# One load queue in the order of use, norms first in the program, and projection banks out of order, in the opening of a hybrid decoder layer

## What was changed

There are four parts. The first loads (x chunks 1 to 6 and the weights v0, pb0, pv1, px00) go to the GpSimd queue in one sequence, `w12w345w6w`, where w is the next weight slab and a digit an x chunk; pb0 now stands ahead of pv1. Slot 5 of the weight slots serves at first as a seventh x buffer, and chunk 7 takes the buffer of chunk 0; the slot returns to the weights after norm 6. The rope tables and the second part of the constants move to the GpSimd queue behind chunk 7 and pk0, and the first `xm` loads wait for chunk 7. The scaling in the norm of an odd chunk goes from ScalarE to VectorE. All eight norms stand ahead of the projections in the program, and one more step of the first SSD group (`group0[6]`) stands in the opening. In the scheduler any of the first 8 waiting tiles of class A, or of the first 3 of class C, may take a bank.

```diff
+BEGIN = "w12w345w6w"
+WINDOW = {"A": 8, "B": 1, "C": 3, "L": 1, "T": 1, "Y": 1}
...
         def room(v):
             k = self.vclass[v]
-            if line[k][head[k]] != v:
+            if v not in line[k][:WINDOW[k]]:
                 return None
...
-    for what in ("pv1", "pb0", "px00", "pk0", "pk1", "px01", "pk2", "pv2", "pb1", "px10", "pk3", "pv3", "px11"):
+    for what in ("pb0", "pv1", "px00", "pk0", "pk1", "px01", "pk2", "pv2", "pb1", "px10", "pk3", "pv3", "px11"):
...
-    def load_x(c, src, buf):
-        return dma("sp", buf, src[c * 128:(c + 1) * 128, :])
-
-    xl = [load_x(0, xp, xst[0])]
-    feed(2)
+    def load_x(c, src, buf, q="sp", after=()):
+        return dma(q, buf, src[c * 128:(c + 1) * 128, :], after)
+
+    freeq.pop()
+    xst.append(at(slotpos[5], [2048], F32))
+    xst.append(xst[0])
+    load_x(0, xp, xst[0])
     dma("sp", CST[:, 0:C_SMALL], cst[:, 0:C_SMALL])
-    for c in range(1, 6):
-        xl.append(load_x(c, xp, xst[c]))
+    for s in BEGIN:
+        if s == "w":
+            feed(1)
+        else:
+            load_x(int(s), xp, xst[int(s)], "pool")
...
-        if c % 2:
-            act(xb[c % 2], xs_, AF.Copy, scale=ss)
-        else:
-            ts(xb[c % 2], xs_, ss, None, ALU.mult)
-        if c + 6 < 8:
-            xl.append(load_x(c + 6, xp, xs_))
-        if c < 4:
-            feed(1, [xl[c]])
-        if c == 2:
-            dma("sp", p_cos.rearrange("p a b -> p (a b)"), rope_p[:, 0, :])
-            dma("sp", p_sin.rearrange("p a b -> p (a b)"), rope_p[:, 1, :])
-            dma("sp", CST[:, C_SMALL:C_END], cst[:, C_SMALL:C_END])
+        ts(xb[c % 2], xs_, ss, None, ALU.mult)
+        if c == 0:
+            last.append(load_x(7, xp, xs_, "pool"))
+            feed(1)
+        if c == 6:
+            freeq.append(5)
+            feed(1)
+        if c == 1:
+            dma("pool", CST[:, C_SMALL:C_END], cst[:, C_SMALL:C_END])
+            dma("pool", p_cos.rearrange("p a b -> p (a b)"), rope_p[:, 0, :])
+            dma("pool", p_sin.rearrange("p a b -> p (a b)"), rope_p[:, 1, :])
         if c == 4 or c == 5:
-            load_x(c - 4, xm, xs_)
+            load_x(c - 4, xm, xs_, "sp", last)
...
     for c in range(8):
         norm_p(c)
+    for c in range(8):
         if c % 2 == 1:
             v0[c // 2]()
             v1[c // 2]()
         if c == 3:
             group0[0]()
             group0[3]()
+            group0[6]()
```

More of the change, by code:

```diff
@@ L177, in schedule @@
             line.setdefault(self.vclass[v], []).append(v)
-        head = {k: 0 for k in line}
         used = {k: 0 for k in line}
@@ L192, in room @@
             for x in line:
-                if x != k and used[x] < RESERVE[x] and head[x] < len(line[x]):
-                    if self.vops[line[x][head[x]]][0] < last:
+                if x != k and used[x] < RESERVE[x] and line[x]:
+                    if self.vops[line[x][0]][0] < last:
                         hold += RESERVE[x] - used[x]
@@ L306, in schedule @@
                 cls = self.vclass[v]
-                head[cls] += 1
+                line[cls].remove(v)
                 used[cls] += self.vbanks[v]
@@ L720, in transpose16 @@
                wv[:, half * 8:half * 8 + 8].unsqueeze(2).to_broadcast([128, 8, 128]), ALU.mult)
+    last = []
     def norm_p(c):
         ss = SS[:, ssr(), 0:1]
-        xs_ = xst[c % 6]
+        xs_ = xst[c]
         act(xb[c % 2], xs_, AF.Square, scale=2048.0 ** -0.5, accum=ss)
@@ L1245, in cons @@
         return (consS if k == "s" else consR)(a, b, i % 2)
-    weave((rest, 0.0, 0.95), (group0[5:] + ssdP(1), 0.0, 0.85), ([(lambda c=c: main_in(c)) for c in range(8)], 0.03, 0.85),
+    weave((rest, 0.0, 0.95), (group0[5:6] + group0[7:] + ssdP(1), 0.0, 0.85), ([(lambda c=c: main_in(c)) for c in range(8)], 0.03, 0.85),
           ([dtM], 0.9, 0.9), (prod(0), 0.9, 1.0))
```

## The computation

```python
def hybrid_mixer(h, w_in, ...):
    proj = jnp.einsum('bsd,df->bsf', h, w_in)
    q, k, v, g, z, xbc, dt = jnp.split(proj, [...], axis=-1)
    y_ret = retention_chunkwise(rope(q), rope(k), v)   # RMS norm per head, * silu(g)
    xbc = silu(causal_depthwise_conv(xbc, conv_w, conv_b))
    y_ssd = ssd_chunked(xs, softplus(dt + dt_bias), a, bm, cm) + d_skip * xs
    ...                                                # * silu(z), RMS norm per group
    return jnp.einsum('bsf,fd->bsd', mix, w_out)

h = h + hybrid_mixer(rmsnorm(h, norm_mix_w), ...)
u = relu(rmsnorm(h, norm_mlp_w) @ w_up)
h = h + (u * u) @ w_down
out = rmsnorm(h, norm_final_w)
```

## The kernel as it stood

| | |
|---|---|
| time, median of 3 | 1711.22 us |
| the profiled execution | 1711.01 us, span 1709.5 us on its slowest core (the eight: 1706.1 to 1709.5) |
| TensorE matmul busy | 1660.3 us (97%) |
| VectorE, ScalarE, GpSimd busy | 699.7, 414.1, 61.9 us |
| TensorE clock granted, mean of the core | 0.995 |
| software DMA queue (GpSimd issues) | 116.07 MB, 39.4% of the engines |
| hardware DMA queue (SP issues) | 37.33 MB, 6.4% |

### One profiled run, no edit

The page is one execution under the profiler, slowest core; times in us unless marked ns, Lnnn a source line. Parts: engine busy times, 40 slices in busy tenths (PEclk is TensorE's granted clock), DMA queues, the critical chain, the costliest instruction groups (busy, mean ns, idle before and its releaser), DMA issues.

```text
span 1709.5 us, 26685 instructions; the slowest of 8 cores (1706.1 to 1709.5 us)
## 1 busy us (share of the span) xinstructions
PE 1660.3 (97%) x10410; PEld 963.2 (56%) x10410; DVE 699.7 (41%) x1296; ACT 414.1 (24%) x773; POOL 61.9 (4%) x117
## 2 busy tenths in 40 slices
PE   3799999999999999999999999999999999999997
PEld 2688888667567766645444444444444444444443
DVE  2477667777855554627321211121211212112135
ACT  3533224767732222102111001110001100011013
POOL 0000000000000000000000000000000000000000
PEclk9899999999999999999999999999999999999999
DMA  9765336213282452770944254443454442544424
GB/s 210 212 139 106 84 61 112 50 34 75 43 171 54 73 100 39 150 158 1 148 74 74 50 99 76 79 80 63 78 96 74 75 74 50 99 77 80 86 62 165
DMA packets 23163, 155.09 MB, mean 91 GB/s; under 512 B 2560, under 2 KB 2816, under 8 KB 5760
## 3 DMA queue, kind: packets, MB, share of 16 engines
q0 software_dynamic: 16272, 116.07, 39.4%
q1 hardware_dynamic: 6768, 37.33, 6.4%
HBM read 261.06 MB, written 8.39 MB: 158 GB/s over the span
## 4 chain that ended last, share of the span: by engine, by line
PE 94%; DMA 2%; DVE 1%; issue 1%; ACT 0%; another core or an unknown queue 0%; SPq 0%; DVEq 0%; ACTq 0%
PE psum L512 92%; DMA arena<-xp 2%; PE psum L515 2%; DVE arena L540 1%; ACT arena L533 0%; DVE arena L549 0%; SPq L502 0%; DVEq L371 0%; DVEq L390 0%; ACTq L390 0%; DVE arena L544 0%
## 5 line engine op out<-in xcount | busy, mean ns | idle before, releaser
L512 PE MATMUL psum<-arena 128*128 128x512 bf16 (+5 forms) x9674 | 1628.1, 330 | 10.2 <-DVE arena L540 9.8
L512 PEld LDWEIGHTS psum<-arena 128*128 128x128 bf16 x9674 | 917.3, 98 | 699.0 <-issue 16.3
L540 DVE TENSOR_TENSOR arena<-arena 128x512 bf16<-128x512 f32 (+6 forms) x351 | 191.1, 550 | 372.2 <-ACT arena L533 363.4
L533 ACT ACTIVATE arena<-psum 128x512 f32<-128x512 f32 (+4 forms) x234 | 130.9, 565 | 799.3 <-PE psum L512 775.4
L540 DVE TENSOR_TENSOR arena<-arena,psum 128x512 f32<-128x512 f32 x190 | 130.0, 687 | 368.5 <-PE psum L512 368.3
L533 ACT ACTIVATE arena<-arena 128x512 bf16<-128x512 f32 (+2 forms) x211 | 159.4, 767 | 388.2 <-DVE arena L540 171.3
L540 DVE TENSOR_TENSOR arena<-psum,arena 128x512 f32<-128x512 f32 (+5 forms) x250 | 175.6, 731 | 160.1 <-PE psum L512 119.9
L549 DVE SCALAR_TENSOR_TENSOR arena<-psum,arena 128x512 f32<-128x512 f32 (+1 forms) x164 | 112.4, 695 | 46.2 <-ACT arena L533 39.6
L533 ACT ACTIVATE arena<-psum,arena 128x128 f32<-128x128 f32 (+3 forms) x212 | 91.1, 512 | 91.8 <-PE psum L512 79.2
L515 PE MATMUL psum<-arena 128*128 128x128 bf16 x736 | 58.0, 225 | 30.1 <-ACT arena L533 16.6
L515 PEld LDWEIGHTS psum<-arena 128*128 128x128 bf16 x736 | 49.5, 101 | 38.0 <-issue 31.2
(11 more groups left out here) (15 smaller groups left out, 15.3 us busy)
## 6 DMA issues: line engine op xcount, KB each, us to landing
arena<-w_up POOLq DMA_DIRECT2D x32, 1024.0 KB, 10.5
arena<-w_down POOLq DMA_DIRECT2D x32, 1024.0 KB, 9.1
arena<-w_ret POOLq DMA_DIRECT2D x22, 1024.0 KB, 10.1
arena<-xm SPq DMA_DIRECT2D x16, 1024.0 KB, 13.1
arena<-xp SPq DMA_DIRECT2D x8, 1024.0 KB, 37.4
arena<-w_xs POOLq DMA_DIRECT2D x8, 1024.0 KB, 10.7
arena<-w_out POOLq DMA_DIRECT2D x8, 1024.0 KB, 9.9
y<-arena SPq DMA_DIRECT2D x14, 512.0 KB, 2.7
```

The lines of the kernel that those rows point to most:

```text
L512: P.op("pe", lambda e: e.matmul(R(out), lhsT=lhsT, rhs=rhs, start=start, stop=stop), [lhsT, rhs], [out], c, lat=163.0)
L533: P.op("act", lambda e: e.activation(out=R(out), in_=R(in_), func=func, **kw), ins, outs, c, lat=0.0, table=table)
L540: P.op(eng, lambda e: e.tensor_tensor(out=R(out), in0=R(a), in1=R(b), op=op), [a, b], [out], dcost(out, True), lat=0.0)
```

## A guess before measuring

The prediction took the arrival of data in the first 85 us as the bound. Idle savings of 5, 2 and 7 us plus about 3 from the clock made 17, less 3 given back: 1697 us, range 1690 to 1705.

## On the chip

Change in run time: -0.56%.

The changed kernel took 1701.95 us (median), against 1710.68 us of the kernel before in the same runs. The ratio is 0.9944 with a 95% interval of 0.9931 to 0.9956, which is 9.6 us faster (1711 x 0.0056; 7.5 to 11.8 by the interval). The forecast was 1697 us with a range of 1690 to 1705. Some executions, of most kernels here, were disturbed by a lower clock on one die or both; ratios leave them out, the medians don't.

What follows compares the result with a forecast made beforehand.

Steps and rivals of the forecast that it cites:

- TensorE decides the span, and all of the gain lies in the first 85 us: Whole kernel: TensorE idles only 2.65 us from 85 to 1700 us, but 37.7 us in the first 85.
- The reason is the order in which data land: Opening: late-used weights land beside early-used x; reordered loads bring x1 near 18 us and x chunk 7 near 55.
- Idle time up to 30 us falls from 25 to 20: First 30 us: TensorE's idle time falls from 25 to about 20 us, 5 saved.
- From 5 to 3 us up to 60 us, from 7.7 to 1 after: TensorE idle time, 30 to 60 us and 60 to 85 us: 2 us saved in the first, 7 in the second.
- About 3 us back from the clock: After 60 us: 17.3 us busy at clock 0.80 shrink by about 3 us if TensorE no longer starves before.
- 3 us given back for bank waits and slower x loads: New schedule and software queue: 3 us taken off the 17 us saving for bank waits and slower x loads.
- The way to the other side: Opening: GpSimd's single queue moves x slower and freer bank order makes gaps between projections, 1716 us; slower given 0.03.

## Afterwards

### Why the direction and the size were nearly right, and the reason was not

The main cause of the 9.6 us (1711 to 1702 us) is the two halves of the change together: the program with all norms first lets TensorE take the projections as the x chunks come, and the new loads bring the last chunk early enough that a false wait, which this order brings with it, costs less. With the loads changed alone the kernel gained 2.4 us; with the order changed alone it lost 8.6; with both it gained 9.6. With the false waits removed the order alone gained 12.1 us, and order and loads 17.6. (The order takes in the free banks and the extra step, the loads the seventh buffer and the scaling on VectorE.) That the time came to lie in the range of 1690 to 1705 us is in part luck: what the forecast gave as the reason, the loads, made 1708.8 us by itself, outside the range.

The false waits: the scheduler notes dependencies in cells of 32 bytes, rows of the transposed x are 2056 bytes, and so the end of chunk 7 and the start of chunk 0 of the next row share a cell, and so do neighbouring chunks. Once all norms stand first in the program, the projections of chunk 0 wait until chunk 7 is written, and those of chunks 0 to 6 for the next chunk. The kernel before had the wait on the neighbour in each pair of chunks, but not the one on chunk 7. With cells of 8 bytes, which free both, the changed kernel took 1693.6 us instead of 1702.0, and the order alone 1699.1 instead of 1720.0. So the false waits cost about 8 us with early loads and about 21 us with the old ones. Most of what the new loads do in the changed kernel is to shorten them: they are worth 18.2 us beside them (8.6 + 9.6), and 5.5 us without them (17.6 - 12.1). The old order with cells of 8 bytes has no run, so it is not shown how much of these gains the cells would bring without the order.

Point by point:

- **"TensorE decides the span, and all of the gain lies in the first 85 us": right.** By 85 us TensorE had done 514 weight loads instead of 422. At the 0.103 us each of the stretch from 110 to 300 us that is about 9.5 us, as much as the whole gain.
- **"The reason is the order in which data land": wrong as the main reason.** The loads alone gave 2.4 us of the 14 that were forecast. In the changed kernel the landings came much as estimated, the second x chunk read at 19.8 us (18 estimated) and the last at 53.4 (55), but the waits that the program derives from its order and its cells didn't let TensorE use them at once. In the kernel with the new loads alone chunk 0 and its weights were there by 16.3 us, its projection waited for chunk 1 until 25.8, and TensorE was idle for 31.5 us up to 85 us, with granted clocks of 0.89 from 30 us and 0.93 from 60.
- **"Idle time up to 30 us falls from 25 to 20": wrong, it fell to 24.8.** This is the step that failed. The estimate took landed data for usable data. The first weights were down by 16.0 us and chunk 0 was copied out by 15.7, but its projection waited for chunk 1, ran a single matmul at 26.6 us and then stopped for chunk 7. With cells of 8 bytes it ran whole at 17.2 us, and TensorE was idle for 20.2 us up to 30 us, which is what the forecast had. With such cells, the same order and the old loads it was idle for 20.6 us: so what was missing here was a matter of the cells more than of the loads. That 4.8 us missed here are about the distance between 1697 us and the 1702 measured is no proof of the size, as a microsecond less of idle time is not a microsecond less of time (see the last section).
- **"From 5 to 3 us up to 60 us, from 7.7 to 1 after": right together,** 3.9 and 0.1 us measured; the first term saved 1.1 us and not 2, the second 7.6 and not 7.
- **"About 3 us back from the clock": right in kind.** In the kernel before, the granted clock was 0.72, 0.50 and 0.75 in the three 5 us stretches from 60 us; TensorE had been busy for 3.2 and 1.9 us of the 5 in the stretches from 55 and 60. In the changed kernel the same stretches are busy for 3.8 to 5.0 us at 1.00. The levels are 2.4 GHz and, at 0.50, 1.2 GHz. The Trainium skill, page "TensorE: Matmul & The Clock Gate", section "What's actually happening", has it that "the default state is throttled, and activity releases the throttle". The fall from 60 us on agrees with it. So does the pace at the start, though not the recorded clock, which reads 1.00 up to 30 us: in the changed kernel 16 transposes took 1.86 us after 12.2 us of idling and again after 10.0, and 1.05 us in the midst of work at 60 us. How many of the 3 us came back isn't separated from the idle time.
- **"3 us given back for bank waits and slower x loads": not found.** The free banks did no harm and rather helped: with banks in order again the changed kernel took 1704.2 us. And nothing shows x slower in the software queue: its second chunk was read at 19.8 us instead of 21.3, though with other loads ahead of it, and the DMA share up to 30 us was about the same (0.93 and 0.92). The Trainium skill, page "DMA: Bandwidth & Descriptors", section "Issuing engines are not separate DMA queues", says that DMAs of the sync and GpSimd engines run on the same 16 DMA engines; the equal shares agree with it.
- **The way to the other side, slower at 1716 us by "new gaps between projections":** this is what the order does with late data. With the loads put back as they were it took 1720 us. These were not bank waits: the same order and loads with cells of 8 bytes took 1699 us.

### What to carry to other kernels

Where a program derives its waits from the order in which it is written and from cells of memory, moving producers ahead of consumers turns every cell that they share into a wait; before such a move, look whether rows and tiles end on cell borders. A projection that runs one matmul and breaks off while its inputs are there is the sign of it. And loads and the order of use are one change: an early landing pays only if the next instruction in line can take it, so test each alone and both together.

### What the runs showed that was not expected

Less idle time didn't show as time where it came with a lower clock. The loads alone cut TensorE's idle time up to 85 us by 6.2 us (37.7 to 31.5) and gained 2.4 us. Counted in weight loads, 464 instead of 422 by 85 us, its lead was about 4.3 us, so work done by then tells more than idle time does; the rest of the difference is open. In 5 us stretches its granted clock was 0.79 from 35 us, 0.53 from 40, 0.86 from 65 and 0.79 from 70, and in those stretches or just ahead of them TensorE was busy for only 2.1 to 3.3 us of 5. The kernel before had one such dip, the changed kernel none.
